# The carry products of both scan directions, in one joint group per chunk

## The chip, the cores and the metric

The kernel runs on one core of one Trainium2 chip. The metric is the device time of one execution in microseconds. The median of three runs of the kernel before is 4577.23 us; the runs lie between 4574.99 and 4577.52 us.

## The reference

Two layers of a backbone for a latent generator, with 1024 latent tokens and 256 context tokens. Each layer projects the tokens once, feeds four mixers (a gated convolution, latent attention, a bidirectional RWKV-7 scan, a bidirectional retention), projects back, and ends in a mixture of 16 experts. The change touches the RWKV-7 scan alone. Its reference, for each of four heads and for each direction, is a recurrence over tokens on a 64 x 64 state:

```python
def step(s, inp):
    w_t, a_t, k_t, v_t, kk_t = inp[:5]
    s = (s * w_t[:, :, None, :]
         - jnp.einsum('bhvk,bhk->bhv', s, kk_t)[..., None] * (kk_t * a_t)[:, :, None, :]
         + v_t[..., None] * k_t[:, :, None, :])
    y = jnp.einsum('bhvk,bhk->bhv', s, inp[5]) if emit else None
    return s, y
state, ys = lax.scan(step, state, xs, reverse=reverse)
```

The forward scan and the backward scan (`reverse`) each run over the context first and then over the latent tokens; their outputs are added. In the last layer no output is wanted for the context tokens.

## The kernel before, in words

The scan is `stage_rwkv_scan` (L1559). It runs four times: two layers, and in each two pairs of heads (`p`), a pair filling the 128 partitions. Nothing else of the program runs beside it: it is a block of its own, in which each engine has a list of instructions written out by hand in program order and waits on semaphores.

The 1280 tokens are 10 tiles of 128, each of two chunks of 64. The token recurrence is turned into matrix products. For a tile, an *inverse* part works on keys, decays and rates alone: masked products of the keys, then a triangular inverse that is doubled in two levels. A *carry* part then takes the state S through the two chunks, one after the other. The loop over `s` has 11 steps: step `s` does the inverse part of tile `s` and the carry part of tile `s - 1`, for both directions d = 0 (forward) and d = 1 (backward), so that the two parts fill each other's waits. The first step has no carry part, the last no inverse part.

These are the pieces of a step, with the names used below (an index 0 or 1 is the direction; a prime marks the second chunk):

- On TensorE: `w1_w2` (L1683, L1687), the last products of the inverse; `products` (L1647), the masked products' raw form; `carry_u` (L1619, L1623), which applies W1 to S and starts the output Y; `m_v` (L1664); `carry_s` (L1634, L1637), which finishes Y and gives the new state; `level_x` (L1656) and `level_t` (L1675), the two products of a doubling level.
- On VectorE: M (L1764), the mask, 128x512; U (L1742), after `carry_u`; S (L1748), the new state, after `carry_s`; Se (L1736), the decayed state; T (L1778), the doubled inverse, after `level_t`; the output copy (L1757, L1760); the block transposes (L1770).
- On ScalarE: copies of W1 and W2 (L1834, L1836), of the `m_v` product (L1845) and of the `level_x` product (L1841).
- On GpSimd: the block diagonals (L1820) and the masked level factors (L1827).

VectorE's list for a step is Se0 Se1, the two transposes, M0 U0 M1 U1, S0 Se0' S1 Se1', T0 U0' T1 U1', S0' T0' and the output copy of direction 0, S1' T1' and that of direction 1. ScalarE's is the W copies of 0 and of 1, then the `m_v` copy and the first `level_x` copy of 0, the same of 1, then the second `level_x` copies.

All products of the scan are 64 x 64 pieces. `HALF` picks 64 of the 128 partitions: those of the operands are set by one index, those of the output by another, so a matmul has one of four places, called *corners* below, written (operand half, output half). Chunk `c` of `carry_s` uses (c, 0) and (c, 1); `carry_u` uses (0, c) and (1, c) for U, and (0, 0) and (1, 1) for Y; `level_x`, `level_t` and `m_v` use (0, 0) and (1, 1) only; `products` uses all four. Direction 0 takes chunk 0 first and direction 1 takes chunk 1 first, so that at any time the two directions stand at opposite chunks (`chunks = [[0, 1], [1, 0]]`).

A `carry_s` waits for its U (`ue`), a `carry_u` for its state (`su`), and for the first chunk also for the W copies (`we`) and the last output copies (`ye`). An fp32 matmul of the code stands in the trace as two MATMUL records.

## Time and profile before

| | before |
|---|---|
| median of three runs | 4577.23 us |
| profiled execution | 4573.04 us |
| its span | 4571.2 us |
| granted TensorE clock over the span | 0.905 |
| PE busy | 3930.5 us, 86% |
| VectorE (DVE) busy | 1476.3 us, 32% |
| the four scans, from first to last VectorE instruction | 86.1, 85.2, 82.8 and 85.0 us |

Busy time is the union of an engine's instructions; for TensorE (PE) the ends are modelled, and many short matmuls lie beside one another. Shares are of the whole program, in which the experts and the projections take most of TensorE's time; the four scans are 7.4% of the span and have limits of their own, which are read in their own stretch. In a timeline row the first column is the start in us from the start of the span, the second the time from the start of the first to the end of the last of the merged instructions, and a bracket at the end gives the idle time before it and who ended it.

### The profile page before, as it was taken

What the parts mean: (1) busy time and instruction counts of PE and PEld (TensorE: products, weight loads), DVE (VectorE), ACT (ScalarE), POOL (GpSimd) and SP (SyncE); (2) the same over time, 40 slices, a digit from 0 to 9 for tenths busy, and PEclk for the clock granted to TensorE, in tenths of its full rate; (3) what the DMA queues carried; (4) which work ended last, traced back from release to release, by engine and by line L of the source; (5) the groups of instructions that cost most, each with busy time, mean ns of one, the idle gap of its engine ahead of it and who ended that gap; (6) DMA issues with size and microseconds to landing.
All of it is one profiled execution on the core that took longest, in us unless ns stands there. A gap on an engine that the chain in (4) does not pass through costs nothing. (4 is left out here: it accounts for less than half of the span.)

```text
span 4571.2 us, 59906 instructions
## 1 busy us (share of the span) xinstructions
PE 3930.5 (86%) x25474; PEld 2198.5 (48%) x25474; DVE 1476.3 (32%) x3027; ACT 799.3 (17%) x1827; POOL 530.3 (12%) x759
## 2 busy tenths in 40 slices
PE   6999779667789599999996999778676895999998
PEld 3654335556744244444443564345564742444444
DVE  2101365567833400000002111454587734100000
ACT  2010134333311000000002010134243310000000
POOL 0000010321300000000001010010421200000000
PEclk8999889678889699999997999779587997999999
DMA  4120130200055466666663220000200045888884
GB/s 161 62 74 19 62 120 1 63 20 12 9 208 219 180 244 244 251 254 255 254 248 90 65 92 19 25 6 1 72 12 17 3 157 226 304 302 327 309 310 161
DMA packets 196120, 623.87 MB, mean 136 GB/s; under 512 B 34472, under 2 KB 47304, under 8 KB 189200
## 3 DMA queue, kind: packets, MB, share of 16 engines
q1 hardware_dynamic: 173488, 548.27, 32.2%
q0 software_dynamic: 22368, 71.78, 5.2%
q8 instruction: 203, 3.33, 0.3%
q14 instruction: 61, 0.50, 0.0%
HBM read 567.03 MB, written 52.97 MB: 136 GB/s over the span
## 5 line engine op out<-in xcount | busy, mean ns | idle before, releaser
L494 PE MATMUL ps<-hT,p_w 128*128 128x512 f32 (+1 forms) x1200 | 454.2, 542 | 19.2 <-DMA p_w<-in_w_in_dram 19.2
L2329 PE MATMUL ps<-moe_w,e_xT 128*128 128x512 f32 x1024 | 451.1, 599 | 0.8 <-ACT e_xT L2391 0.8
L2366 PE MATMUL ps<-moe_w,e_hT 128*128 128x512 f32 x1024 | 445.9, 594 | 6.0 <-ACT e_hT L2410 6.0
L2336 PE MATMUL ps<-moe_w,e_xT 128*128 128x512 f32 x1024 | 444.7, 592 | 0.0
L497 PE MATMUL ps<-p_w,hT 128*128 128x272 f32 (+3 forms) x1248 | 398.3, 482 | 0.0
L494 PEld LDWEIGHTS ps<-hT,p_w 128*128 128x128 f32 x1200 | 229.9, 192 | 242.3 <-issue 214.1
L2432 DVE TENSOR_TENSOR e_hid<-e_hid,ps 128x512 f32<-128x512 f32 x64 | 44.1, 689 | 838.4 <-PE ps L2336 838.4
L2329 PEld LDWEIGHTS ps<-moe_w,e_xT 128*128 128x128 f32 x1024 | 195.3, 192 | 246.8 <-issue 245.5
L497 PEld LDWEIGHTS ps<-p_w,hT 128*128 128x128 f32 x1248 | 235.8, 190 | 162.3 <-issue 138.5
L2336 PEld LDWEIGHTS ps<-moe_w,e_xT 128*128 128x128 f32 x1024 | 194.9, 190 | 244.5 <-issue 244.5
L2366 PEld LDWEIGHTS ps<-moe_w,e_hT 128*128 128x128 f32 x1024 | 192.3, 190 | 238.7 <-issue 238.7
L2013 PE MATMUL ps<-o_w,yT 128*128 128x512 f32 x576 | 263.8, 614 | 32.3 <-DMA o_w<-in_w_out_dram 23.5
L2013 PEld LDWEIGHTS ps<-o_w,yT 128*128 128x128 f32 x576 | 110.4, 196 | 170.4 <-issue 134.6
L874 PE MATMUL ps<-mla_KT,mla_QT 96*128 96x512 f32 (+1 forms) x400 | 182.1, 541 | 6.6 <-ACT a_pr L998 4.6
L2442 DVE SCALAR_TENSOR_TENSOR e_ye<-ps,all_gate,e_rows 128x1024 f32<-128x1024 f32 x32 | 41.1, 1284 | 427.3 <-PE ps L2366 427.3
L2403 ACT ACTIVATE e_hid<-ps 128x512 f32<-128x512 f32 x64 | 34.7, 594 | 716.3 <-PE ps L2329 716.3
L886 PEld LDWEIGHTS ps<-all_tabs,a_pr 128*128 128x128 f32 x656 | 74.4, 142 | 127.6 <-issue 86.5
L582 DVE COPY p_zo<-ps 128x272 f32<-128x272 f32 (+3 forms) x39 | 21.6, 553 | 343.8 <-PE ps L497 343.8
L886 PE MATMUL ps<-all_tabs,a_pr 128*128 128x128 f32 x656 | 111.1, 283 | 19.3 <-ACT a_pt L943 13.8
L964 DVE TENSOR_REDUCE a_mx<-ps 128x1 f32<-128x1280 f32 (+1 forms) x72 | 98.5, 1368 | 54.6 <-PE ps L874 54.6
L2287 POOL DMA_INDIRECT x_rows<-e_ye,all_tok x16 | 25.7, 1608 | 766.4 <-DVE e_ye L2442 766.4
L2345 PE MATMUL ps<-moe_w,e_xTc 128*32 128x512 f32 x1024 | 113.2, 594 | 0.0
(344 smaller groups left out, 5423.8 us busy)
## 6 DMA issues: line engine op xcount, KB each, us to landing
moe_w<-in_w_gate_dram SPq DMA_DIRECT2D x64, 2048.0 KB, 13.1
moe_w<-in_w_up_dram SPq DMA_DIRECT2D x64, 2048.0 KB, 10.7
moe_w<-in_w_down_dram SPq DMA_DIRECT2D x64, 2048.0 KB, 17.0
o_mod_w<-in_w_ada_dram SPq DMA_DIRECT2D x24, 1024.0 KB, 10.6
p_w<-in_w_in_dram SPq DMA_DIRECT2D x10, 2048.0 KB, 8.1
m_mod_w<-in_w_ada_dram SPq DMA_DIRECT2D x16, 1024.0 KB, 6.5
r_z<-z_rows SPq DMA_DIRECT2D x20, 512.0 KB, 3.3
z_rows<-p_zo POOLq DMA_DIRECT2D x36, 256.0 KB, 2.3
```

The costliest lines, as they stand in the source:

```text
L494: ins = nc.tensor.matmul(ps[:, j % NB, 0:tw], w[:, n % RW, k, m * P:(m + 1) * P], hT[:, k, t0:t0 + tw], start=(k == 0), stop=(k == KT - 1))
L497: ins = nc.tensor.matmul(ps[:, j % NB, 0:hi - lo], hT[:, k, m * P:(m + 1) * P], w[:, n % RW, k, lo:hi], start=(k == 0), stop=(k == KT - 1))
L874: ins = nc.tensor.matmul(ps[:, SB[u % 2] + i, 0:w], QT[0:QK, h, t * P:(t + 1) * P], KTr[0:QK, h, n:n + w], start=True, stop=True)
L886: ins = nc.tensor.transpose(ps[:, TB, k * P:(k + 1) * P], pr[:, u % NP, (k0 + k) * P:(k0 + k + 1) * P], g.ident)
L964: link(nc.vector.reduce_max(mx[:, s % 2, 0:1], src, AX_X))
L2013: ins = nc.tensor.matmul(ps[:, 2 * (n % 2) + half, :], yT[:, k, t * P:(t + 1) * P], w[:, k, half * 512:(half + 1) * 512], start=(k == 0), ...
L2329: ins = nc.tensor.matmul(ps[:, c, :], xT[:, 4 * half + k], wp[:, k, c * 512:(c + 1) * 512], start=(half == 0 and k == 0), stop=(half == 1 ...
L2336: ins = nc.tensor.matmul(ps[:, 2 + c, :], xT[:, 4 * half + k], wp[:, k, c * 512:(c + 1) * 512], start=(half == 0 and k == 0), stop=(half = ...
L2345: ins = nc.tensor.matmul(ps[32 * q:32 * q + 32, 4, :], xTc[:, 4 * half + k], (wg, wu)[q // 2][:, k, (q % 2) * 512:(q % 2 + 1) * 512], star ...
L2366: ins = nc.tensor.matmul(ps[:, 6 + c, :], hT2[:, 4 * half + k], wp[:, k, c * 512:(c + 1) * 512], start=(half == 0 and k == 0), stop=(half ...
L2432: nc.vector.tensor_tensor(hid[:, h], hid[:, h], ps[:, 2 + c], ALU.mult).then_inc(*hd.up())
L2442: nc.vector.scalar_tensor_tensor(ye[:, e % 2], bank(ps, 6, D), g.gate[:, 0, e:e + 1], rows[:], ALU.mult, ALU.mult).then_inc(*yd.up())
```

## The change

`carry_u` and `carry_s` lose their direction argument. Each now waits for both directions' semaphores first, then issues the matmuls of the two directions in turn, and signals each direction at its own last matmul. In the loop over `s` the two calls of each stand as one, behind the pieces of the inverse that stood between them: `products` of both directions come first, then one `carry_u`; `m_v` of both, then one `carry_s`, then `level_x` of both; `level_t` of both, then `carry_u`; second `level_x` of both, `carry_s`, second `level_t` of both. The lists of the other engines are the same, instruction by instruction.

```diff
@@ -1607,36 +1607,50 @@
         with nc.Block() as block:
             @block.tensor
             def _(pe):
-                def carry_u(d, s, q):
-
-                    n, c = 2 * s + q, chunks[d][q]
-                    pe.wait_ge(*su[d].at(n + 1))
-                    if q == 0:
-                        pe.wait_ge(*we[d].at(s + 1))
-                        if n_y(d, s):
-                            pe.wait_ge(*ye[d].at(n_y(d, s)))
+                def carry_u(s, q):
+
+                    n = 2 * s + q
+                    for d in DD:
+                        pe.wait_ge(*su[d].at(n + 1))
+                        if q == 0:
+                            pe.wait_ge(*we[d].at(s + 1))
+                            if n_y(d, s):
+                                pe.wait_ge(*ye[d].at(n_y(d, s)))
+                    last = [None, None]
                     for h in range(2):
-                        ins = nc.tensor.matmul(ps[HALF[c], CA[d] + h, Uc], W1[d][HALF[h], HALF[c]], S[d][HALF[h], n % 3],
-                                               start=True, stop=True, skip_group_check=True)
-                    if has_y(d, s):
+                        for d in DD:
+                            c = chunks[d][q]
+                            last[d] = nc.tensor.matmul(ps[HALF[c], CA[d] + h, Uc], W1[d][HALF[h], HALF[c]], S[d][HALF[h], n % 3],
+                                                       start=True, stop=True, skip_group_check=True)
+                    for h in range(2):
+                        for d in DD:
+                            c = chunks[d][q]
+                            if has_y(d, s):
+                                last[d] = nc.tensor.matmul(ps[HALF[h], CA[d] + c, Yc], S[d][HALF[h], n % 3], KR[d][HALF[h], 1, toks(d, s, c)],
+                                                           start=True, stop=False, skip_group_check=True)
+                    for d in DD:
+                        last[d].then_inc(*umm[d].up())
+
+                def carry_s(s, q):
+
+                    n = 2 * s + q
+                    for d in DD:
+                        pe.wait_ge(*ue[d].at(n + 1))
+                    last = [None, None]
+                    for a in (2, 1):
                         for h in range(2):
-                            ins = nc.tensor.matmul(ps[HALF[h], CA[d] + c, Yc], S[d][HALF[h], n % 3], KR[d][HALF[h], 1, toks(d, s, c)],
-                                                   start=True, stop=False, skip_group_check=True)
-                    ins.then_inc(*umm[d].up())
-
-                def carry_s(d, s, q):
-
-                    n, c = 2 * s + q, chunks[d][q]
-                    pe.wait_ge(*ue[d].at(n + 1))
-                    for a, right in ((2, rows(d, s, 3)), (1, U[d])):
-                        if has_y(d, s):
-                            for h in range(2):
-                                nc.tensor.matmul(ps[HALF[h], CA[d] + c, Yc], right[HALF[c], HALF[h]], UM[d][HALF[c], s % 2, h, 2 * a - 1],
-                                                 start=False, stop=(a == 1), skip_group_check=True)
+                            for d in DD:
+                                c, right = chunks[d][q], rows(d, s, 3) if a == 2 else U[d]
+                                if has_y(d, s):
+                                    nc.tensor.matmul(ps[HALF[h], CA[d] + c, Yc], right[HALF[c], HALF[h]], UM[d][HALF[c], s % 2, h, 2 * a - 1],
+                                                     start=False, stop=(a == 1), skip_group_check=True)
                         for h in range(2):
-                            ins = nc.tensor.matmul(ps[HALF[h], CA[d] + c, Sc], rows(d, s, a)[HALF[c], HALF[h]], right[HALF[c], HALF[h]],
-                                                   start=(a == 2 and not has_y(d, s)), stop=(a == 1), skip_group_check=True)
-                    ins.then_inc(*smm[d].up())
+                            for d in DD:
+                                c, right = chunks[d][q], rows(d, s, 3) if a == 2 else U[d]
+                                last[d] = nc.tensor.matmul(ps[HALF[h], CA[d] + c, Sc], rows(d, s, a)[HALF[c], HALF[h]], right[HALF[c], HALF[h]],
+                                                           start=(a == 2 and not has_y(d, s)), stop=(a == 1), skip_group_check=True)
+                    for d in DD:
+                        last[d].then_inc(*smm[d].up())
 
                 def products(d, s):
                     if s:
@@ -1696,31 +1710,29 @@
                     for d in DD:
                         if inv:
                             products(d, s)
-                        if car:
-                            carry_u(d, s - 1, 0)
+                    if car:
+                        carry_u(s - 1, 0)
                     for d in DD:
                         if inv:
                             m_v(d, s)
-                        if car:
-                            carry_s(d, s - 1, 0)
+                    if car:
+                        carry_s(s - 1, 0)
+                    for d in DD:
                         if inv:
                             level_x(d, s, 0)
                     for d in DD:
                         if inv:
                             level_t(d, s, 0)
-                        if car:
-                            carry_u(d, s - 1, 1)
-                    if inv:
-                        level_x(0, s, 1)
                     if car:
-                        carry_s(0, s - 1, 1)
-                    if inv:
-                        level_x(1, s, 1)
-                        level_t(0, s, 1)
+                        carry_u(s - 1, 1)
+                    for d in DD:
+                        if inv:
+                            level_x(d, s, 1)
                     if car:
-                        carry_s(1, s - 1, 1)
-                    if inv:
-                        level_t(1, s, 1)
+                        carry_s(s - 1, 1)
+                    for d in DD:
+                        if inv:
+                            level_t(d, s, 1)
 
             @block.vector
             def _(dve):
```

The order on TensorE at three places of one step follows. The tile names end in the direction: `S0`, `U0`, `UM0`, `X0`, `TS0` belong to direction 0. The first place is the head of a step, `products` and the first `carry_u`; before:

```order
L1647 MATMUL ps<-rw0_KR0,rw0_BK0 64x128 x8
L1619 MATMUL ps<-s00_S0,s00_W10 64x64 x2
L1623 MATMUL ps<-rw0_KR0,s00_S0 64x64 x2
L1647 MATMUL ps<-rw0_KR1,rw0_BK1 64x128 x8
L1619 MATMUL ps<-s00_S1,s00_W11 64x64 x2
L1623 MATMUL ps<-rw0_KR1,s00_S1 64x64 x2
```

and now:

```order
L1661 MATMUL ps<-rw0_KR0,rw0_BK0 64x128 x8
L1661 MATMUL ps<-rw0_KR1,rw0_BK1 64x128 x8
L1623 MATMUL ps<-s00_S0,s00_W10 64x64
L1623 MATMUL ps<-s00_S1,s00_W11 64x64
L1623 MATMUL ps<-s00_S0,s00_W10 64x64
L1623 MATMUL ps<-s00_S1,s00_W11 64x64
L1629 MATMUL ps<-rw0_KR0,s00_S0 64x64
L1629 MATMUL ps<-rw0_KR1,s00_S1 64x64
L1629 MATMUL ps<-rw0_KR0,s00_S0 64x64
L1629 MATMUL ps<-rw0_KR1,s00_S1 64x64
```

Direction 0's `carry_u` stood ahead of direction 1's `products` and now stands behind them, in turn with direction 1's.

The second place is the first `carry_s` (L1634, L1637; now L1645, L1650), with the first `level_x` (L1656; now L1670) and `level_t` (L1675; now L1689); before:

```order
L1634 MATMUL ps<-s00_UM0,rp00_wide 64x64 x2
L1637 MATMUL ps<-rp00_wide 64x64 x2
L1634 MATMUL ps<-s00_UM0,s00_U0 64x64 x2
L1637 MATMUL ps<-s00_U0,rp00_wide 64x64 x2
L1656 MATMUL ps<-s00_TS0,s00_NL0 64x64 x4
L1664 MATMUL ps<-rp00_wide,s00_UM1 64x64 x4
L1634 MATMUL ps<-s00_UM1,rp00_wide 64x64 x2
L1637 MATMUL ps<-rp00_wide 64x64 x2
L1634 MATMUL ps<-s00_UM1,s00_U1 64x64 x2
L1637 MATMUL ps<-s00_U1,rp00_wide 64x64 x2
L1656 MATMUL ps<-s00_TS1,s00_NL1 64x64 x4
L1675 MATMUL ps<-s00_X0,s00_TS0 64x64 x4
```

and now, from the middle of the joint group on:

```order
L1650 MATMUL ps<-rp00_wide 64x64 x4
L1645 MATMUL ps<-s00_UM0,s00_U0 64x64
L1645 MATMUL ps<-s00_UM1,s00_U1 64x64
L1645 MATMUL ps<-s00_UM0,s00_U0 64x64
L1645 MATMUL ps<-s00_UM1,s00_U1 64x64
L1650 MATMUL ps<-s00_U0,rp00_wide 64x64
L1650 MATMUL ps<-s00_U1,rp00_wide 64x64
L1650 MATMUL ps<-s00_U0,rp00_wide 64x64
L1650 MATMUL ps<-s00_U1,rp00_wide 64x64
L1670 MATMUL ps<-s00_TS0,s00_NL0 64x64 x4
L1670 MATMUL ps<-s00_TS1,s00_NL1 64x64 x4
L1689 MATMUL ps<-s00_X0,s00_TS0 64x64 x4
```

Direction 0's `level_x` stood behind direction 0's `carry_s` and ahead of direction 1's, and now stands behind both.

The third place is the second half of the step, the second `carry_s` with the second level; before:

```order
L1656 MATMUL ps<-s00_TS0,s00_NL0 64x64 x4
L1634 MATMUL ps<-s00_UM0,rp00_wide 64x64 x2
L1637 MATMUL ps<-rp00_wide 64x64 x2
L1634 MATMUL ps<-s00_UM0,s00_U0 64x64 x2
L1637 MATMUL ps<-s00_U0,rp00_wide 64x64 x2
L1656 MATMUL ps<-s00_TS1,s00_NL1 64x64 x4
L1675 MATMUL ps<-s00_TS0,s00_X0 64x64 x4
L1634 MATMUL ps<-s00_UM1,rp00_wide 64x64 x2
L1637 MATMUL ps<-rp00_wide 64x64 x2
L1634 MATMUL ps<-s00_UM1,s00_U1 64x64 x2
L1637 MATMUL ps<-s00_U1,rp00_wide 64x64 x2
L1675 MATMUL ps<-s00_TS1,s00_X1 64x64 x4
```

and now, again from the middle of the joint group on:

```order
L1650 MATMUL ps<-rp00_wide 64x64 x4
L1645 MATMUL ps<-s00_UM0,s00_U0 64x64
L1645 MATMUL ps<-s00_UM1,s00_U1 64x64
L1645 MATMUL ps<-s00_UM0,s00_U0 64x64
L1645 MATMUL ps<-s00_UM1,s00_U1 64x64
L1650 MATMUL ps<-s00_U0,rp00_wide 64x64
L1650 MATMUL ps<-s00_U1,rp00_wide 64x64
L1650 MATMUL ps<-s00_U0,rp00_wide 64x64
L1650 MATMUL ps<-s00_U1,rp00_wide 64x64
L1689 MATMUL ps<-s00_TS0,s00_X0 64x64 x4
L1689 MATMUL ps<-s00_TS1,s00_X1 64x64 x4
```

Direction 0's group stood ahead of direction 1's `level_x`; now one group holds both directions, and both second `level_t` stand behind it.

## Rows read from the trace of the kernel before

**Rows 1.** Busy time by engine in the four scans, and their sum.
```profile
core 0: us, PE busy (x) PEld busy (x) DVE busy (x) ACT busy (x) POOL busy (x), PEclk, DMA share, GB/s
...
sum 339.10, PE 318.93 PEld 298.47 DVE 267.01 ACT 116.89 POOL 114.87; mean PE 79.73 PEld 74.62 DVE 66.75 ACT 29.22 POOL 28.72
```
**Rows 2.** Timeline of VectorE in one step: start us, length us, what.
```profile
1043.78 0.65 DVE L1764 TENSOR_TENSOR s_UM<-ps,rw_masks 128x512 f32<-128x512 f32 x1
1044.35 0.27 DVE L1742 SCALAR_TENSOR_TENSOR s_U<-ps,s_W 64x128 f32<-64x128 f32 x1
1044.55 0.67 DVE L1764 TENSOR_TENSOR s_UM<-ps,rw_masks 128x512 f32<-128x512 f32 x1
1045.25 0.29 DVE L1742 SCALAR_TENSOR_TENSOR s_U<-ps,s_W 64x128 f32<-64x128 f32 x1
1045.57 0.28 DVE L1748 SCALAR_TENSOR_TENSOR s_S<-ps,rw_ET,s_Se 128x64 f32<-128x64 f32 x1
...
1046.40 0.28 DVE L1748 SCALAR_TENSOR_TENSOR s_S<-ps,rw_ET,s_Se 128x64 f32<-128x64 f32 x1 [0.19 <-PE ps L1637]
...
1047.07 0.42 DVE L1778 TENSOR_TENSOR s_TS<-s_TS,ps 128x256 f32<-128x256 f32 x1
1047.52 0.29 DVE L1742 SCALAR_TENSOR_TENSOR s_U<-ps,s_W 64x128 f32<-64x128 f32 x1
1047.85 0.42 DVE L1778 TENSOR_TENSOR s_TS<-s_TS,ps 128x256 f32<-128x256 f32 x1
1048.19 0.28 DVE L1742 SCALAR_TENSOR_TENSOR s_U<-ps,s_W 64x128 f32<-64x128 f32 x1
1048.60 0.28 DVE L1748 SCALAR_TENSOR_TENSOR s_S<-ps,rw_ET,s_Se 128x64 f32<-128x64 f32 x1
1049.14 0.29 DVE L1778 TENSOR_TENSOR s_TS<-s_TS,ps 128x128 f32<-128x128 f32 x1 [0.25 <-PE ps L1675]
...
1051.69 0.65 DVE L1764 TENSOR_TENSOR s_UM<-ps,rw_masks 128x512 f32<-128x512 f32 x1
```
**Rows 3.** Timeline of TensorE, same step: `products`, `carry_u` of direction 1.
```profile
1043.70 0.67 PE L1647 MATMUL ps<-rw_KR,rw_BK 64*64 64x128 f32 x16
1044.19 0.22 PE L1623 MATMUL ps<-rw_KR,s_S 64*64 64x64 f32 x1
1044.19 0.23 PE L1619 MATMUL ps<-s_S,s_W 64*64 64x64 f32 x2
...
1044.32 0.28 PE L1623 MATMUL ps<-rw_KR,s_S 64*64 64x64 f32 x2
```
**Rows 4.** Timeline of TensorE: `carry_s` of direction 0, then `level_x`.
```profile
1044.68 0.27 PE L1634 MATMUL ps<-s_UM,rp_wide 64*64 64x64 f32 x1
...
1045.12 0.27 PE L1656 MATMUL ps<-s_TS,s_NL 64*64 64x64 f32 x1
...
1047.87 0.33 PE L1634 MATMUL ps<-s_UM,rp_wide 64*64 64x64 f32 x4
...
1048.27 0.28 PE L1637 MATMUL ps<-s_U,rp_wide 64*64 64x64 f32 x4
1048.42 0.45 PE L1656 MATMUL ps<-s_TS,s_NL 64*64 64x64 f32 x8
```
**Rows 5.** Timeline of ScalarE in the same step.
```profile
1043.12 0.53 ACT L1836 COPY s_W<-ps 64x128 f32<-64x128 f32 x2
...
1045.68 0.27 ACT L1841 COPY s_X<-ps 128x128 f32<-128x128 f32 x1 [0.43 <-PE ps L1656]
1045.91 0.27 ACT L1845 COPY s_MV<-ps 128x128 f32<-128x128 f32 x1
```
**Rows 6.** Timeline of VectorE in the first scan's last step.
```profile
1092.46 0.29 DVE L1742 SCALAR_TENSOR_TENSOR s_U<-ps,s_W 64x128 f32<-64x128 f32 x1 [0.42 <-PE ps L1623]
1092.82 0.28 DVE L1748 SCALAR_TENSOR_TENSOR s_S<-ps,rw_ET,s_Se 128x64 f32<-128x64 f32 x1
```
**Rows 7.** Busy time and granted clock in the first scan's first step.
```profile
1009.00:1017.00 8.00, 5.74 (x120) 5.09 (x120) 3.14 (x9) 2.18 (x8) 2.89 (x8) 0.79 0.01 3
```

## The prediction

> **What bounds the kernel now.** I read the page first, which puts most of the span into the experts and projections, where the change has no instruction. The scan's own stretch was read next: the four scans take 339.10 us, in which TensorE counts 318.93 us as busy and VectorE 267.01 [rows 1]. The first number misleads, since short matmuls lie beside one another in it, so the step was read from the timelines, first VectorE's, then what each of its waits ended on.
>
> Rows 2 show one step. From the mask M0 of direction 0 at 1043.78 to the next one at 1051.69 it takes 7.91 us. Counted from M0, VectorE starts M0 0, U0 0.57, M1 0.77, U1 1.47, S0 1.79, S1 2.62, T0 3.29, U0' 3.74, T1 4.07, U1' 4.41, S0' 4.82, T0' 5.36. The reader is to see that most of them stand back to back: M0 to U0 0.57, U0 to M1 0.20, M1 to U1 0.70, U1 to S0 0.32, T0 to U0' 0.45, U0' to T1 0.33, T1 to U1' 0.34. Only S1 and T0' carry a bracket with a wait on TensorE, 0.19 and 0.25. So VectorE's list sets the pace, and TensorE's results mostly lie ready when VectorE comes to them. They lie ready because direction 0's product runs while VectorE still works for direction 1: `carry_s` of direction 0 starts at 1044.68 [rows 4], under M1, and its S0 then follows U1 with no idle time [rows 2].
>
> **What one group costs.** In the second half U0' ends at 1047.81 (1047.52 + 0.29) and the first matmul of `carry_s` starts at 1047.87, 0.06 later; the sixteen records end at 1048.55 (1048.27 + 0.28), 0.68 after the first; S0' starts 0.05 behind that [rows 2, 4]. So from the end of a U to its S it is 0.06 + 0.68 + 0.05 = 0.79 us. The group uses two corners, eight records in each. A `level_x` puts four records into each of two corners and takes 0.45 [rows 4]: four more in a corner are 0.23, 0.058 each. `products`, sixteen records of twice the width over all four corners, take only 0.67 [rows 3], so four corners do work beside one another. The two directions stand at opposite chunks, hence a joint `carry_s` has eight records in each of four corners. Its price lies between 0.68 (all beside one another) and 0.68 + 8 x 0.058 = 1.14 (one direction behind the other). I take 0.68, because rows 3 show four corners at work. A joint `carry_u` has six records in each of the corners (0, 0) and (1, 1) where one direction's has four at most: direction 0's last comes as before, direction 1's 2 x 0.058 = 0.12 later.
>
> **The change, step by step.** Nothing is computed anew; what costs is that each joint group waits for the later direction, and that the inverse's pieces stand behind it in TensorE's list. In us from M0:
>
> - U0. `products` of direction 1 are held by the W copies, which end at 1043.65 [rows 5], and start at 1043.70 as before [rows 3]. Direction 0's `carry_u` now stands behind them; the one that stands there today ends at 1044.60 (1044.32 + 0.28) [rows 3], which is 0.82. U0 starts at 0.87, not 0.57.
> - M1 and U1 follow in VectorE's list by 0.20 and 0.70: 1.07 and 1.77. U1 ends at 2.06.
> - The joint `carry_s` waits for U1, and S0 starts 0.79 behind its end: 2.85 instead of 1.79. This is the first large term, 1.06. S1 follows by the 0.64 of S and Se, 3.49.
> - T0. `level_x` of direction 0 stood behind its own `carry_s` and started 0.44 after the latter's first matmul (1044.68 to 1045.12) [rows 4]; now 2.12 + 0.44 = 2.56. ScalarE copies it 0.56 after its start (1045.12 to 1045.68), for 0.27 [rows 4, 5], so `level_t` starts at about 3.45 and, with eight records in each of two corners like a `carry_s`, ends at 4.13: T0 at 4.18 instead of 3.29. VectorE would be there at 3.49 + 0.67 = 4.16 in any case (S1 to T0) [rows 2].
> - U0'. ScalarE's list has the `m_v` copy between its two `level_x` copies, 0.23 each [rows 5], so direction 1's is done at 3.85 and its `level_t` starts at 3.91. The joint `carry_u` stands behind it and finds the corners free 0.52 later (eight records of 0.058, and 0.05 by which a first record is longer than the others, 0.27 against 0.22 [rows 3, 4]), at 4.43; as at the head of the step its first direction takes 0.41 (1044.19 to 1044.60) [rows 3]: U0' at 4.89 instead of 3.74.
> - T1 and U1' follow by 0.33 and 0.34: 5.22 and 5.56; U1' ends at 5.84. The second joint `carry_s` waits for that: S0' at 6.63 instead of 4.82, a second large term.
> - T0'. The second `level_t` of direction 0 stood beside direction 1's `carry_s` and now stands behind the joint group: corners free at 5.90 + 0.52 = 6.42, plus 0.40 (0.45 without the late start): T0' at about 6.88 instead of 5.36.
>
> From T0' to the next M0 nothing changes its order: 2.55 us as before [rows 2]. So the step becomes 7.91 + 1.52 = 9.43 us. The unknown is how fast one engine answers another in the new order. If each of the two halves is 0.1 us quicker than worked out, the step is longer by 1.3; if a hop from engine to engine of 0.06 comes in once more at four places, by 1.75.
>
> Of the eleven steps of a scan, nine have both parts: 4 x 9 x 1.52 = 55 us. In the last step S0 starts 0.36 after U1 began, since direction 0's group ran under U1's wait [rows 6]; joint, U1 comes 0.12 later and S0 is 0.29 + 0.79 behind its start, that is 0.84 later, and the second chunk repeats half of it or more: about 1.2 us, 5 us in four scans. The first step has no carry; there `level_x` of direction 0 waits for the mask of direction 1, at least 0.2 us, 1 us in all. Sum: 61 us, on a profiled execution of 4573.04 us, and the median of the runs is 4.2 us above that: 4577.2 + 61 = 4638; I say 4640.
>
> What the sum leaves out is the clock. TensorE does the same work in a longer step. In the first step, with the inverse part alone, the mean granted clock was 0.79 [rows 7], that is part of it at 1.2 GHz; over the whole span it is 0.905. In a step now some 3.7 us of TensorE's products stand on the path; where a step falls to the lower level, up to that much is added. Three steps in forty would be 10 us; ten would be 37.
>
> **The rivals.**
>
> *The group is serial.* If the records of a joint group start one behind the other, `carry_s` costs 1.14 at two places of 36 steps: 2 x 0.46 x 36 = 33 us more, 4673. For it: each matmul of the code is two records in the same corner, and the second must wait for the first. The Trainium skill, TensorE: Matmul & The Clock Gate, section "Part 3: Packing small matmuls — row/col tiling", says that matmuls start and end in strict program order; by that rule a joint group, which puts a second record of one corner ahead of another corner's first, could not spread over four corners, and the sum would be this rival's. Against it: in rows 3 a record of L1623 starts at 1044.19 together with those of L1619 that stand ahead of it, and two-corner groups already hold 16 records in the time of eight [rows 4]. Chance 0.1.
>
> *TensorE's own time decides, and the change is faster.* Two separate `carry_s` put eight records of 0.058 each, 0.46 us, into two corners and leave the other two empty; joint, this is saved twice a step: 0.93 x 40 = 37 us, 4540. It decides if S0 and S0' wait for TensorE's list rather than for VectorE's. For it speaks the busy count of rows 1; against it, that S0 follows U1 without a gap, and that the saving starts only after U1, when today's first group is already over [rows 2, 4]. Chance 0.08.
>
> *Half of it.* If TensorE, after a wait, gives the inverse's pieces sooner than the list says (they are held only by the corners), T0 and T0' move little and only S0 and S0' are late, some 0.7 us in a step: 4 x 9 x 0.7 = 25 us, 4602. Against it: a wait in TensorE's list holds all that is behind it. Chance 0.07.
>
> *The change does nothing that can be measured*: only if the waits of VectorE took up both delays, 0.19 + 0.25 us of idle time against 1.06 and 1.81. Chance 0.03.
>
> **How the numbers follow.** The forecast, 4640, has 0.72; its own range is 4577 + 4 x 9 x 1.3 + 5 = 4629 to 4577 + 4 x 9 x 1.75 + 6 + 37 (clock) = 4683. The range given reaches down to the half case and up to the serial one with some steps at the lower clock: 4600 to 4688. A difference of 0.2%, 9.2 us, is about what a measurement of this kernel can tell from none. Faster: 0.08. Same: 0.04, the last rival and a little of the third. Slower: 0.88.
>
> **What would show it.** In the changed profile the step from M0 to M0 should be 9.3 to 9.7 us; S0 and S0' should carry brackets of about 0.7 us with a wait on TensorE's `carry_s`, where S0 has none today; U0 about 0.3. A joint `carry_s` should have its 32 records in about 0.68 us; over 1 us would be the serial rival. VectorE's busy time should stay near 267 us while the four scans grow to about 400. It is wrong if S0 still follows U1 by 0.32, or if the scans' share of the lower clock grows so far that it outweighs the waits.

## The result, and the profile after

| | before | after |
|---|---|---|
| median of four runs, us | 4576.11 | 4641.44 |
| lowest to highest, us | 4573.58 to 4577.52 | 4631.53 to 4658.38 |
| profiled execution, us (its span) | 4573.04 (4571.2) | 4637.05 (4635.3) |
| the four scans in it, us | 339.10 | 418.10 |
| the rest of the span, us | 4232.1 | 4217.2 |
| median step from M0 to M0, us | 7.93 | 9.89 |

The changed kernel takes 1.0147 times as long (95% interval 1.0115 to 1.0179). The forecast was 4640.

The windows of the four scans after the change, and their sum, answer to [rows 1]:

```profile
core 0: us, PE busy (x) PEld busy (x) DVE busy (x) ACT busy (x) POOL busy (x), PEclk, DMA share, GB/s
1008.30:1113.30 105.00, 80.58 (x2548) 68.71 (x2539) 66.75 (x220) 27.58 (x120) 28.50 (x78) 0.98 0.01 4
1205.80:1313.00 107.20, 81.44 (x2547) 69.62 (x2539) 66.48 (x220) 27.59 (x120) 28.55 (x78) 0.97 0.01 3
...
sum 418.10, PE 319.74 PEld 271.94 DVE 264.73 ACT 110.36 POOL 113.87; mean PE 79.94 PEld 67.99 DVE 66.18 ACT 27.59 POOL 28.47
```

The scans are 79.0 us longer, while TensorE's busy time went from 318.93 to 319.74 us and VectorE's from 267.01 to 264.73. Nobody works longer; the added time is waiting. VectorE's timeline of one step shows where (start us, length us, what; it answers to [rows 2]):

```profile
1046.17 0.67 DVE L1776 TENSOR_TENSOR s_UM<-ps,rw_masks 128x512 f32<-128x512 f32 x1
1047.26 0.28 DVE L1754 SCALAR_TENSOR_TENSOR s_U<-ps,s_W 64x128 f32<-64x128 f32 x1 [0.42 <-PE ps L1629]
1047.47 0.67 DVE L1776 TENSOR_TENSOR s_UM<-ps,rw_masks 128x512 f32<-128x512 f32 x1
1048.17 0.29 DVE L1754 SCALAR_TENSOR_TENSOR s_U<-ps,s_W 64x128 f32<-64x128 f32 x1
1049.35 0.28 DVE L1760 SCALAR_TENSOR_TENSOR s_S<-ps,rw_ET,s_Se 128x64 f32<-128x64 f32 x1 [0.88 <-PE ps L1650]
1049.96 0.28 DVE L1760 SCALAR_TENSOR_TENSOR s_S<-ps,rw_ET,s_Se 128x64 f32<-128x64 f32 x1
1050.68 0.42 DVE L1790 TENSOR_TENSOR s_TS<-s_TS,ps 128x256 f32<-128x256 f32 x1
1051.52 0.29 DVE L1754 SCALAR_TENSOR_TENSOR s_U<-ps,s_W 64x128 f32<-64x128 f32 x1 [0.42 <-PE ps L1629]
1051.84 0.42 DVE L1790 TENSOR_TENSOR s_TS<-s_TS,ps 128x256 f32<-128x256 f32 x1
1052.18 0.28 DVE L1754 SCALAR_TENSOR_TENSOR s_U<-ps,s_W 64x128 f32<-64x128 f32 x1
1053.37 0.28 DVE L1760 SCALAR_TENSOR_TENSOR s_S<-ps,rw_ET,s_Se 128x64 f32<-128x64 f32 x1 [0.91 <-PE ps L1650]
1053.60 0.29 DVE L1790 TENSOR_TENSOR s_TS<-s_TS,ps 128x128 f32<-128x128 f32 x1
1056.06 0.67 DVE L1776 TENSOR_TENSOR s_UM<-ps,rw_masks 128x512 f32<-128x512 f32 x1
```

The reader is to see four brackets that were not there: U0 and U0' wait 0.42 us for the joint `carry_u` (L1629), S0 and S0' 0.88 and 0.91 for the joint `carry_s` (L1650). The two old waits, at S1 and T0', are gone. The step is 9.89 us. TensorE's timeline of the same step has the two groups (it answers to [rows 3, 4]):

```profile
1046.62 0.29 PE L1623 MATMUL ps<-s_S,s_W 64*64 64x64 f32 x8
1046.73 0.45 PE L1629 MATMUL ps<-rw_KR,s_S 64*64 64x64 f32 x8
...
1048.61 0.34 PE L1645 MATMUL ps<-s_UM,rp_wide 64*64 64x64 f32 x8
1048.75 0.33 PE L1650 MATMUL ps<-rp_wide 64*64 64x64 f32 x8
1048.87 0.33 PE L1645 MATMUL ps<-s_UM,s_U 64*64 64x64 f32 x8
1048.98 0.33 PE L1650 MATMUL ps<-s_U,rp_wide 64*64 64x64 f32 x8
...
1050.66 0.27 PE L1623 MATMUL ps<-s_S,s_W 64*64 64x64 f32 x1
...
1050.82 0.22 PE L1689 MATMUL ps<-s_TS,s_X 64*64 64x64 f32 x2
...
1050.99 0.45 PE L1629 MATMUL ps<-rw_KR,s_S 64*64 64x64 f32 x8
...
1052.41 0.39 PE L1670 MATMUL ps<-s_TS,s_NL 64*64 64x64 f32 x6 [0.71 <-DVE s_TS L1790]
1052.61 0.24 PE L1645 MATMUL ps<-s_UM,rp_wide 64*64 64x64 f32 x1
```

The 32 records of the joint `carry_s` go from 1048.61 to 1049.31 (1048.98 + 0.33): 0.70 us, about as long as one direction's 16 took before (0.68). The corners do work side by side. But the group starts at 1048.61, behind the end of U1 at 1048.46 (1048.17 + 0.29), where direction 0's group used to start 0.90 after M0 (1044.68 less 1043.78), under M1.

### The profile page after: what moved, and what is told of

Same layout as the page of the kernel before. It is cut to its first block and busy times, and to the rows that moved or that the text cites. A ratio compares the mean times of both kernels' runs of the same rounds, so it can differ in the third digit from the quotient of the medians.

```text
span 4635.3 us, 60058 instructions
## 1 busy us (share of the span) xinstructions
PE 3919.0 (85%) x25474; PEld 2159.5 (47%) x25474; DVE 1473.9 (32%) x3027; ACT 793.0 (17%) x1827; POOL 529.2 (11%) x759
```

## The experiments

**The theory.** VectorE makes U of direction 0 and of direction 1 0.91 us apart, with M1 between them. A joint group starts at the later one, so that direction 0's product no longer hides under VectorE's work for direction 1; and whatever stands behind it in TensorE's list waits too. **The rivals.** (a) Not the joining but the new order costs: pieces of the inverse that stand ahead of a group, and wait for direction 1, hold it. (b) One of the two groups alone brings the loss. (c) The loss is not in the scan's waits, but follows from a lower granted clock in longer steps. The steps below are medians over the eight steps between the second M0 and the last in each of the four scans; "scans" is the sum of the four, from VectorE's first instruction to its last in each. Each ratio is to runs of the kernel before on the same chip.

| kernel | step, us | scans, us | ratio to before, 95% interval |
|---|---|---|---|
| before | 7.93 | 339.0 | 1 |
| after | 9.89 | 418.3 | 1.0147, 1.0115 to 1.0179 |
| order_only | 10.05 | 407.9 | 1.0131, 1.0100 to 1.0163 |
| joint_u | 8.92 | 376.3 | 1.0065, 1.0038 to 1.0092 |
| joint_s | 9.00 | 384.0 | 1.0077, 1.0048 to 1.0106 |
| joint_one_wait | 9.80 | 412.5 | 1.0150, 1.0118 to 1.0182 |
| after_again | 9.89 | 417.0 | 1.0154, 1.0119 to 1.0189 |
| x_ahead | 9.81 | 415.8 | 1.0133, 1.0099 to 1.0167 |
| u_first | 9.52 | 405.8 | 1.0130, 1.0093 to 1.0167 |
| transpose_late | 8.12 | 341.4 | 1.0001, 0.9982 to 1.0020 |
| s_wait_alone | 9.10 | 386.4 | 1.0099, 1.0070 to 1.0129 |
| u_order_alone | 8.68 | 361.3 | 1.0080, 1.0051 to 1.0108 |

### order_only: the new order with separate groups

From after; `carry_u` and `carry_s` are those of before, each with its own wait, one direction behind the other where the joint group stood.

```diff
-                    if car:
-                        carry_s(s - 1, 0)
+                    for d in DD:
+                        if car:
+                            carry_s(d, s - 1, 0)
...
```

> The changed kernel's order on TensorE, but each direction's carry_u and carry_s again a group of its own with its own waits (direction 0's, then direction 1's, next to each other). If only the common wait for both directions costs, most of the 64 us comes back: a step (mask to mask) near 8.2 us, the kernel near 4590 us. If the order itself costs, because carry_s of direction 0 now stands behind m_v of direction 1, which waits for the second mask, and level_x behind both carry_s, the step stays near 9.4 to 9.5 and the kernel at 4625 us. I expect the second: in the trace of the changed kernel m_v of direction 1 starts 0.42 us before the joint group, so that much of the 1.97 us is all the common wait can add in the first half.

Measured: a step of 10.05 us and 4634.37 us in the median (4627.78 to 4642.87). TensorE's timeline shows what holds `carry_s` of direction 0:

```profile
1061.04 0.38 PE L1664 MATMUL ps<-rp_wide,s_UM 64*64 64x64 f32 x5 [0.66 <-DVE s_UM L1766]
1061.21 0.27 PE L1634 MATMUL ps<-s_UM,rp_wide 64*64 64x64 f32 x1
```

and VectorE's what follows from it:

```profile
1059.13 0.67 DVE L1766 TENSOR_TENSOR s_UM<-ps,rw_masks 128x512 f32<-128x512 f32 x1
1060.11 0.28 DVE L1744 SCALAR_TENSOR_TENSOR s_U<-ps,s_W 64x128 f32<-64x128 f32 x1 [0.30 <-PE ps L1623]
...
1062.01 0.28 DVE L1750 SCALAR_TENSOR_TENSOR s_S<-ps,rw_ET,s_Se 128x64 f32<-128x64 f32 x1 [0.69 <-PE ps L1637]
...
1066.18 0.29 DVE L1750 SCALAR_TENSOR_TENSOR s_S<-ps,rw_ET,s_Se 128x64 f32<-128x64 f32 x1 [0.91 <-PE ps L1637]
```

U0 was ready at 1060.39, yet the group starts at 1061.21, because `m_v` of direction 1 (L1664) stands ahead of it and waited 0.66 us for M1. S0 comes 2.88 after M0, against 3.18 joint. So rival (a) is a cause that is enough by itself; the step was even longer than the 9.4 to 9.5 expected. But it doesn't exclude the theory: two causes that are each enough hide one another. In the steps with both parts the common wait of the changed kernel adds little to what this order costs already: there S0 comes 0.30 later than here, the next M0 no later.

The scans are nevertheless 10 us shorter than in after, because of the last step. It has no inverse part, so order_only's list there is that of before, and the four scans end 4.38, 4.37, 4.37 and 4.88 us after ScalarE's last W copy, in after 7.40, 7.20, 7.34 and 7.48 us. In that step it is mostly the joining that costs. Rival (c) falls here: order_only's four scans have a mean granted clock of 1.00, 1.00, 1.00 and 0.99, not below that of before (0.97, 0.98, 1.00 and 0.97), and together are 69 us longer.

### joint_u and joint_s: one group at a time

joint_u, from before: the joint `carry_u` of after, called behind both directions' `products` and both `level_t`; `carry_s` stays as it was.

```diff
-                        if car:
-                            carry_u(d, s - 1, 0)
+                    if car:
+                        carry_u(s - 1, 0)
...
```

> The kernel before with carry_u alone joint, at the changed kernel's places; carry_s as before. Theory that the second product group's wait (for the later U) is all: step near 7.9, time unchanged at 4577. My working: U0 starts 0.3 to 0.5 later, and U0' behind direction 1's level_t by up to 0.4 more, so the step is 8.7 to 8.8 us, 30 us in all, 4607 us.

joint_s, from before: the joint `carry_s`, with `m_v` and the levels in pairs around it, as in after.

```diff
-                        if car:
-                            carry_s(d, s - 1, 0)
+                    if car:
+                        carry_s(s - 1, 0)
+                    for d in DD:
                         if inv:
                             level_x(d, s, 0)
...
```

> The kernel before with carry_s alone joint, and m_v and level_x of both directions around it in pairs as in the changed kernel; carry_u as before. My working: S0 behind U1 and 0.89 us of group and hops in both halves, step 9.0 to 9.15 us, 4617 us. With the run that has carry_u alone joint: if the two causes are separate, their gains over 7.91 add up to the 1.98 us of the changed kernel; if one hides the other, the sum is larger.

Measured: 4599.73 us (4592.08 to 4619.33) and 4605.45 us (4604.29 to 4611.73). VectorE's timeline of joint_u, where M0 is at 1037.66, has its new waits at U0 and U0':

```profile
1038.72 0.28 DVE L1749 SCALAR_TENSOR_TENSOR s_U<-ps,s_W 64x128 f32<-64x128 f32 x1 [0.41 <-PE ps L1629]
...
1042.41 0.29 DVE L1749 SCALAR_TENSOR_TENSOR s_U<-ps,s_W 64x128 f32<-64x128 f32 x1 [0.53 <-PE ps L1629]
```

and that of joint_s, with M0 at 1043.71, at S0 and S0':

```profile
1046.38 0.28 DVE L1753 SCALAR_TENSOR_TENSOR s_S<-ps,rw_ET,s_Se 128x64 f32<-128x64 f32 x1 [0.88 <-PE ps L1643]
...
1050.01 0.28 DVE L1753 SCALAR_TENSOR_TENSOR s_S<-ps,rw_ET,s_Se 128x64 f32<-128x64 f32 x1 [0.91 <-PE ps L1643]
```

The scans grow by 37 and 45 us, together 82, beside the 79 of the whole change. Each group alone brings about half, and rival (b) falls. That the halves add up doesn't show that the two are independent: order_only shows that causes overlap here.

### s_wait_alone and u_order_alone: wait and place apart

order_only left open whether the joint wait costs by itself. In s_wait_alone, from before, `carry_s` is joint, but no piece of direction 1's inverse that could wait stands ahead of it.

```diff
+                    if inv:
+                        m_v(0, s)
+                        level_x(0, s, 0)
+                    if car:
+                        carry_s(s - 1, 0)
+                    if inv:
+                        m_v(1, s)
+                        level_x(1, s, 0)
...
```

> The kernel before with carry_s alone joint, as in the run joint_s (step 9.00 us, four scans 45 us longer), but with nothing of direction 1's inverse ahead of the joint group: m_v and level_x of direction 0, the joint carry_s, then those of direction 1; in the second half the first direction's level_x, the joint carry_s, then the rest. If the common wait for both U is enough by itself, the step stays at 9.0 to 9.3 us and the scans at 45 us or more above before. If the group is late because it stands behind direction 1's m_v and level_x, which wait for M1 and T1, the step falls below 8.5 us.

In u_order_alone, from before, `carry_u` stays separate and only moves behind both `products` and both `level_t`.

```diff
                         if inv:
                             products(d, s)
+                    for d in DD:
                         if car:
                             carry_u(d, s - 1, 0)
...
```

> The kernel before with carry_u of both directions behind both products, and behind both level_t, but as separate groups with their own waits; carry_s as before. Its partner is the run joint_u (step 8.92 us, scans 37 us longer). If the common wait and the alternation of the joint carry_u cost, the step falls to about 8.0 us. If the place behind direction 1's products and level_t is enough by itself, the step stays at 8.6 to 8.9 us, and U0 still starts about 1 us after the mask M0 where it did 0.58 before.

Measured for s_wait_alone: 4617.76 us (4600.19 to 4622.20), step 9.10. S0 on VectorE:

```profile
1059.17 0.28 DVE L1753 SCALAR_TENSOR_TENSOR s_S<-ps,rw_ET,s_Se 128x64 f32<-128x64 f32 x1 [0.89 <-PE ps L1643]
```

M0 is at 1056.50, so S0 comes 2.67 behind it, as in joint_s, and the scans grow by 47 us. S0 is 0.88 later than in before (1.79), since no work of VectorE covers the group any more. The wait for the later U is enough without the pieces of direction 1 ahead of the group; the theory holds for `carry_s`. For u_order_alone 4606.13 us (4591.51 to 4610.43) and a step of 8.68, on VectorE with M0 at 1054.96:

```profile
1055.91 0.28 DVE L1744 SCALAR_TENSOR_TENSOR s_U<-ps,s_W 64x128 f32<-64x128 f32 x1 [0.30 <-PE ps L1623]
```

U0 is at 0.95, where before has 0.57 and joint_u 1.06. Of joint_u's 37 us in the scans 22 are there without any joining. For `carry_u` the place is the larger part: direction 0's group stands behind `products` of direction 1, which wait for ScalarE's copies. Of the 15 us that joining adds, about 9 lie in the steps (8.92 less 8.68, 36 times): U0 comes another 0.11 later, about what two more records in each shared corner take (2 x 0.058, by the prediction's reading of [rows 4]).

### joint_one_wait: the second wait at the head of the group

U of both directions raises one semaphore, so that the joint `carry_s` waits once, not twice.

```diff
-                    for d in DD:
-                        pe.wait_ge(*ue[d].at(n + 1))
+                    pe.wait_ge(*uej.at(2 * (n + 1)))
...
```

> The changed kernel, with both U signalling one semaphore, so that the joint carry_s waits once and not twice. In the trace of the changed kernel the first matmul of the joint group starts 0.15 us after U1 ends, where one wait took 0.06. If the second wait is the reason, the start falls to about 0.06 to 0.08, the step by 0.08 to 0.17 us (two groups in a step) and the time by 3 to 6 us, to about 4635 us. If the start is late for another reason (the two directions' matmuls in turn), nothing changes.

Measured: 4643.03 us (4632.09 to 4645.67); the scans 412.5 us. U1, S0 and the later S0' on VectorE:

```profile
1059.17 0.29 DVE L1754 SCALAR_TENSOR_TENSOR s_U<-ps,s_W 64x128 f32<-64x128 f32 x1
1060.26 0.28 DVE L1760 SCALAR_TENSOR_TENSOR s_S<-ps,rw_ET,s_Se 128x64 f32<-128x64 f32 x1 [0.80 <-PE ps L1650]
...
1064.27 0.28 DVE L1760 SCALAR_TENSOR_TENSOR s_S<-ps,rw_ET,s_Se 128x64 f32<-128x64 f32 x1 [0.91 <-PE ps L1650]
```

and the first records on TensorE:

```profile
1059.52 0.35 PE L1645 MATMUL ps<-s_UM,rp_wide 64*64 64x64 f32 x8
```

The first matmul starts 0.06 after U1 ends (1059.46), against 0.15 with two waits: the second wait costs 0.09 us. In the second half the first matmul comes 0.05 after U1' too (1063.42, U1' ends at 1063.37), but S0' is no earlier: records of direction 1's `level_x` still start until 1063.55 in two of the group's corners. The scans are 6 us shorter than in after; in the median of whole runs that can't be told.

### x_ahead and u_first: can the joint group be had for less?

x_ahead puts `level_x` of both directions ahead of the joint `carry_s`; u_first has VectorE make both U before M1, and on TensorE `m_v` and `level_x` of direction 1, which wait for M1, go behind the joint `carry_s`. Of u_first the edit on VectorE is shown.

```diff
                             m_v(d, s)
+                            level_x(d, s, 0)
                     if car:
                         carry_s(s - 1, 0)
                     for d in DD:
                         if inv:
-                            level_x(d, s, 0)
...
```

> The changed kernel, with the first level_x of both directions ahead of the first joint carry_s instead of behind it. If T0 and what follows is late because level_x stands behind the group, the step falls by about 0.9 us (what T0 lost), to 9.0 us and 4608 us. If the common wait for U1 is what sets the pace, and level_x only stands in its shadow, the step stays within 0.1 of 9.89 us and the time near 4640 us: S0 would be later, since the group then also stands behind direction 1's level_x. I expect the second.

```diff
+                    if inv:
+                        masked(0, s)
                     for d in DD:
-                        if inv:
-                            masked(d, s)
                         if car:
                             carry_u(d, s - 1, 0)
+                    if inv:
+                        masked(1, s)
...
```

> The changed kernel, with VectorE's U1 ahead of the second mask M1 in the first half, and on TensorE m_v and level_x of direction 1 behind the joint carry_s. If the wait for U1, which stands behind 0.70 us of M1, is what makes the first half late, S0 comes 0.7 us earlier, of which M1, now 0.3 later, takes some back: step 9.4 to 9.5 us, 4626 us. If the first half is late because of TensorE's order alone, the step stays at 9.89.

Measured for x_ahead: 4632.42 us (4626.10 to 4646.76). With M0 at 1055.14, S0 is later, not earlier:

```profile
1058.69 0.28 DVE L1758 SCALAR_TENSOR_TENSOR s_S<-ps,rw_ET,s_Se 128x64 f32<-128x64 f32 x1 [1.25 <-PE ps L1650]
```

That is 3.55 after M0, against 3.18 in after, since the group now stands behind direction 1's `level_x` as well, which waits for the factors that GpSimd makes from M1 (done at 1057.65) and starts at 1057.71, 0.27 after the end of U1; T0 is later by 0.25 (4.76), U0' earlier by 0.07 only (5.28), and the step stays at 9.81. For u_first 4626.81 us (4623.78 to 4639.10), on VectorE:

```profile
1050.10 0.67 DVE L1776 TENSOR_TENSOR s_UM<-ps,rw_masks 128x512 f32<-128x512 f32 x1
1051.19 0.61 DVE L1754 SCALAR_TENSOR_TENSOR s_U<-ps,s_W 64x128 f32<-64x128 f32 x2 [0.42 <-PE ps L1629]
1051.83 0.69 DVE L1776 TENSOR_TENSOR s_UM<-ps,rw_masks 128x512 f32<-128x512 f32 x1
1052.68 0.28 DVE L1760 SCALAR_TENSOR_TENSOR s_S<-ps,rw_ET,s_Se 128x64 f32<-128x64 f32 x1 [0.16 <-PE ps L1650]
```

With the two U side by side the group runs under M1 again, S0's wait falls from 0.88 to 0.16, and S0 comes 0.60 earlier after M0 (2.58). That is the theory from its other side, but not by itself: the late U1 and direction 1's `m_v` ahead of the group are both gone here, and this run doesn't tell them apart, as s_wait_alone does. The step falls by 0.37 only, since M1 and direction 1's inverse are now later. It is still 1.0130 times before.

### transpose_late: is VectorE's list the bound in before?

From before; `block_rows` of direction 1, a transpose on VectorE, moves from ahead of M0 to behind U1.

```diff
-                    for d in DD:
-                        if inv:
-                            block_rows(d, s)
+                    if inv:
+                        block_rows(0, s)
...
+                    if inv:
+                        block_rows(1, s)
```

> The kernel before with one edit on VectorE: the block transpose of direction 1 behind U1 instead of ahead of M0. In the kernel before M0 starts right behind that transpose, which waits 0.2 us for GpSimd. If VectorE's list between the T1' of one step and the M0 of the next is on the path, the step falls from 7.91 to 7.7 us and the kernel by 5 to 10 us, to about 4568 us. If products of direction 0 come no earlier than M0 does now (they end 0.07 us before it), the transpose only moves: no change, or up to 10 us slower, since direction 1's level_x waits for it.

Measured: 4568.41 us (4555.40 to 4585.29), no difference, and a step of 8.12 against 7.93. On VectorE:

```profile
1037.80 0.69 DVE L1764 TENSOR_TENSOR s_UM<-ps,rw_masks 128x512 f32<-128x512 f32 x1 [0.42 <-PE ps L1647]
...
1039.98 0.28 DVE L1748 SCALAR_TENSOR_TENSOR s_S<-ps,rw_ET,s_Se 128x64 f32<-128x64 f32 x1
```

The first guess, 7.7 us, missed. M0 now has a wait of 0.42 for `products`: it was due no earlier, and VectorE's list and the way over TensorE to M0 end almost together there. The transpose then stands in S0's way. "VectorE's list sets the pace" fits before between M0 and T0 (but for the 0.19 at S1), not the stretch ahead of M0. None of the orders tried here beats before.

### after_again: the changed kernel once more

The changed kernel without an edit, beside new runs of the kernel before.

> The changed kernel unaltered, once more beside the kernel before. The scans of the first profile took 79 us more than before, the whole execution only 64. If the other 15 us are a lasting effect of the change on what follows the scans, the same stages are again 15 us shorter. If they come from TensorE's granted clock, which in retention was 0.68 against 0.58 in the kernel before, though no instruction there differs, the difference moves from profile to profile by ten us or more, and the four scans stay at about 418 us.

Measured: 4643.29 us (4632.60 to 4646.61), beside 4567.03 for before there. The step is 9.89 again and the scans 417.0 us. The rest of the span is 4227.9 us, where the first profile of after has 4217.2.

Issuing the products of `carry_s` that don't need U ahead of its wait was not tried on the chip.

## Why the prediction came out as it did

**The mechanism was right in the main, but not complete.** Most signs named ahead stand in the rows, the waits larger than forecast: brackets at S0 and S0' that end on `carry_s` (0.88 and 0.91, forecast about 0.7), U0 held by `carry_u` (0.42, forecast 0.3), the scans longer (418 us, forecast about 400), and VectorE's busy time near its old value. s_wait_alone shows the wait for U1 as enough by itself. What the prediction did not name is the piece ahead of the group: `m_v` of direction 1, which waits for M1, holds direction 0's product in the new order even without a joint group (order_only). "Half of it", in which T0 moves little, falls: T0 moved from 3.29 to 4.51 after M0 (forecast 4.18), 1.33 behind S0 as worked out.

**The serial group fell.** 32 records in 0.70 us, not 1.14. The Trainium skill, TensorE: Matmul & The Clock Gate, section "Part 3: Packing small matmuls — row/col tiling", has matmuls start and end in strict program order; of the starts this trace does not agree: the second joint `carry_u` has its first record (L1623) at 1050.66, while records of `level_t` (L1689), listed ahead of it, start as late as 1050.82. The measurement decides.

**"TensorE's own time decides" fell too.** The corners' time was saved (32 records in the time of 16), and the step grew by 1.96: the group that is shorter starts 2.44 after M0 (1048.61 less 1046.17), where direction 0's started at 0.90.

**The step was under-sized: 9.43 forecast, 9.89 measured, above the 9.3 to 9.7 given.** By the two rows of M0, U, S and T the misses are these:

- U0 at 1.09, not 0.87: 0.22. The term that failed is "direction 0's last comes as before". The joint `carry_u` takes 0.56 from its first record to the last (1046.62 to 1047.18), where the forecast took the 0.41 of the separate group in [rows 3]. That direction 0 shares the delay of the two fuller corners is shown by U0 itself: 0.95 after M0 with separate groups at the same place (u_order_alone), 1.06 in joint_u. The first record also came 0.04 later than assumed, and the answer of VectorE took 0.08 (1047.18 to 1047.26), not 0.05.
- U1 to S0 1.18, not 1.08: 0.10. Of it 0.09 is the second wait, which joint_one_wait took away; the forecast took the 0.06 of a group with one wait [rows 2, 4].
- T0 to U0' 0.84, not 0.71: 0.13. The second joint `carry_u` begins at 1050.66, nearly when worked out (4.49 after M0 against 4.43), but shares its corners with the last records of `level_t` and ends at 1051.44 (1050.99 + 0.45), 0.78 later, not 0.41.
- U1' to S0' 1.19, not 1.07: 0.12. Here one wait fewer wins nothing (joint_one_wait still has 0.91 at S0'); `level_x` of direction 1 had waited for T1 until 1052.41, stands just ahead of the group in the list, and its records run among the group's.
- T0' to the next M0 2.46, not 2.55: 0.09 back.

Together 0.48, beside 0.46 measured. The hop that was allowed for "at four places" was there, but its bound, 1.75, was too tight.

**The last step was under-sized by about half.** Forecast 1.2 us a scan, measured some 2.5. Before, U0 came ahead of the rows shown in [rows 6]:

```profile
1091.75 0.28 DVE L1742 SCALAR_TENSOR_TENSOR s_U<-ps,s_W 64x128 f32<-64x128 f32 x1 [0.77 <-PE ps L1623]
```

VectorE's timeline of the first scan's last step after the change:

```profile
1106.87 0.61 DVE L1754 SCALAR_TENSOR_TENSOR s_U<-ps,s_W 64x128 f32<-64x128 f32 x2 [1.78 <-PE ps L1629]
1108.42 0.28 DVE L1760 SCALAR_TENSOR_TENSOR s_S<-ps,rw_ET,s_Se 128x64 f32<-128x64 f32 x1 [0.94 <-PE ps L1650]
...
1110.53 0.61 DVE L1754 SCALAR_TENSOR_TENSOR s_U<-ps,s_W 64x128 f32<-64x128 f32 x2 [0.93 <-PE ps L1629]
1112.45 0.28 DVE L1760 SCALAR_TENSOR_TENSOR s_S<-ps,rw_ET,s_Se 128x64 f32<-128x64 f32 x1 [1.32 <-PE ps L1650]
```

U0 and U1 now come one behind the other after the group (0.61 for the two), where U0 ran 0.71 ahead of U1 (1092.46 less 1091.75) and S0 came 0.36 behind U1's start [rows 6]; now S0 starts 1.55 behind the first U. From the end of ScalarE's last W copy to the scan's end it is 7.40 us, before 4.81. "Joint, U1 comes 0.12 later" is one step that failed: counted from the end of that W copy, U1 starts at 1.25, before at 0.66, and S0 at 2.49, before at 1.02. That is 1.47 later, not 0.84: direction 0's group waits for both copies, and both U follow it in VectorE's list. The other is "half of it or more" for the second chunk: from S0 to the end it is 1.12 longer, where 0.36 was added (1.2 less 0.84). A small part is the clock. The windows of this step's two halves after the change:

```profile
1105.90:1109.50 3.60, 1.39 (x52) 1.16 (x53) 1.55 (x6) 0.03 (x1) 0.00 (x0) 0.81 0.00 0
1109.50:1113.30 3.80, 2.06 (x48) 1.71 (x48) 1.52 (x7) 0.00 (x0) 0.00 (x0) 0.50 0.02 4
```

TensorE was busy for 1.39 of the 3.60 us in the first, in which the clock fell, and the second runs wholly at 1.2 GHz. The joint `carry_s` takes 1.14 us there, not 0.77 as in the half before it, and the joint `carry_u` 0.97, not 0.58: 0.76 us. But the kernel before lost time there too: from the last W copy to the end its scans take 4.81, 4.92, 4.38 and 5.07 us, order_only with the same list, almost wholly at the higher level in three of its four scans, 4.37 or 4.38. That is some 0.4 us a scan on average, so that the clock explains about 0.3 us of the 2.5, an estimate from these rows.

**The clock inside the steps was rightly left small.** Of the 32 steps in the medians above one fell to the lower level (12.65 us, in the second scan), 2.8 us over the others. With about 0.3 in each of four last steps that is some 4 us of the 79 for rival (c), as an estimate. In the profiles the scans spend 20 us at 1.2 GHz, before 13; order_only, nearly as slow as after, spends 1.3.

**Two errors met, and that is luck.** The account of the profiled executions:

| term | forecast, us | measured, us |
|---|---|---|
| 36 steps | 55 | 70 (36 times 1.94, the mean of the 32 steps above) |
| four last steps | 5 | 10 |
| four first steps | 1 | -1 |
| the four scans | 61 | 79 |
| the rest of the program | 0 | -15 |
| profiled execution | 61 | 64 |

So the forecast was near the time partly because the scan's miss of 18 us met 15 us in stages whose instructions are the same. Eight of these fifteen are in the first layer's retention. Its window before:

```profile
841.50:944.20 102.70, 65.34 (x460) 54.51 (x460) 62.16 (x136) 25.00 (x61) 50.04 (x59) 0.58 0.23 70
```

and after:

```profile
845.10:939.80 94.70, 54.68 (x460) 45.13 (x460) 62.08 (x136) 25.11 (x61) 50.01 (x59) 0.68 0.25 76
```

The same 460 matmuls, at a mean granted clock of 0.58 and 0.68. In the twelve profiles of all kernels the rest lies between 4217 and 4242 us with no order by kernel, and in after_again 11 us above the first profile of after; so it is a spread from execution to execution and no effect of the change. Beside the later runs of before the changed kernel is 76 us longer (after_again, 4643.29 to 4567.03), about what its scans are. Why the clock in retention differs between executions stays open. First steps, from the first M0 to the second, came out shorter because two of before's four held 3.4 us at 1.2 GHz (8.07 and 8.12 us) and none of after's did; beside the other two (7.11 and 7.15) those of after (7.39 to 7.44) are 0.3 longer, as forecast.

## What to carry to other kernels

Joining two independent chains' products saves time in TensorE's corners, and pays only where TensorE's own time is waited for; the price is that the group starts at the later operand, here 0.91 us after the earlier, and that the work which covered the first chain's product (M1) is over by then: S0 waits 0.89 us in s_wait_alone. u_first, which brings the operands together with M1 behind them and takes direction 1's `m_v` out of the way, cut S0's wait from 0.88 to 0.16 us, though the step only from 9.89 to 9.52. In an engine that takes its list in order, the same price is paid without joining, when one chain's piece stands behind a piece of the other that waits: look at what stands ahead of a group before looking at the group. A sum that comes out right should be checked term by term against the trace, stage by stage, the untouched stages too.

## What the runs showed of the hardware

- A second semaphore wait ahead of a group of matmuls cost 0.09 us: 0.15 from the end of the last operand's instruction to the first matmul with two waits, 0.06 with one (after and joint_one_wait).
- Eight records in each of four corners took 0.70 us, and in two corners 0.68 [rows 4]; in a stretch wholly at 1.2 GHz the four corners took 1.14 us.
- Stages with the same instructions spread by about 25 us in 4230 between executions; before's runs on the later chips lie between 4561 and 4584 us, wider than its first three.
